# The order of the small products inside the span: one head after the other, or the two heads of a pair in turn

## What was changed

The function takes a pair in place of a head and its innermost loop goes over the two heads, so that two products that follow one another lie in different halves of the rows and go to different banks. The 32 products, their operands and their places are the same. Its semaphore is raised once a pair.

```diff
-            dve.wait_ge(m["intra_done"], GH)
+            dve.wait_ge(m["intra_done"], GP)
...
-            def intra(h):
+            def intra(i):
...
-                i, rows = h // 2, slice((h % 2) * GDK, (h % 2 + 1) * GDK)
+
                 for t in range(2):
                     for n in range(NCHUNK):
                         w, at = (n + 1) * QC, i * SPAN + t * P + n * QC
-                        last = mm(ps[0:w, 4 + h % 2, at:at + QC], kd[rows, n, i, t, 0:w],
-                                  q_dec[rows, i, n * QC:(n + 1) * QC], start=True, stop=True,
-                                  skip_group_check=True)
+                        for j in range(2):
+                            rows = slice(j * GDK, (j + 1) * GDK)
+                            last = mm(ps[0:w, 4 + j, at:at + QC], kd[rows, n, i, t, 0:w],
+                                      q_dec[rows, i, n * QC:(n + 1) * QC], start=True, stop=True,
+                                      skip_group_check=True)
                 last.then_inc(m["intra_done"], 1)
...
                 if u in (KT_TILES - 2, KT_TILES - 1):
-                    for h in range(2):
-                        intra(2 * (u - KT_TILES + 2) + h)
+                    intra(u - KT_TILES + 2)
```

## The computation

```python
b = jnp.cumsum(chunks(log_a), axis=3)
q_dec = qc * jnp.exp(b)
k_dec = kc * jnp.exp(-b)
causal = jnp.tril(jnp.ones((GLA_CHUNK, GLA_CHUNK), dtype=bool))
attn = jnp.where(causal, jnp.einsum('bhncd,bhnsd->bhncs', q_dec, k_dec), 0.0)
o_intra = jnp.einsum('bhncs,bhnsv->bhncv', attn, vc)
```

## The kernel as it stood

| | |
|---|---|
| time, median of 3 runs | 680.5 us (678.76 to 683.92) |
| profiled execution: time / span of the slowest core | 681.64 / 679.8 us |
| TensorE matmul busy, weight load busy | 539.6 us (79%), 357.7 us (53%) |
| VectorE, ScalarE, GpSimd busy | 405.3, 294.9, 205.0 us |
| chain that ended last, by engine | TensorE 44%, DMA 35%, VectorE 12%, ScalarE 6% |
| granted TensorE clock, the 8 cores | 0.929 to 0.955 |

### Its profile

One profiled execution on the slowest core, in us unless ns is written; L12 is line 12 of the kernel. 1 busy time (PEld: TensorE's weight loads), 2 busy tenths in 40 slices (PEclk: granted clock), 3 DMA queues, 4 the chain that ended last, 5 costly groups with the idle time before them and its releaser, 6 DMA issues.

```text
span 679.8 us, 7135 instructions; the slowest of 8 cores (667.7 to 679.8 us)
## 1 busy us (share of the span) xinstructions
PE 539.6 (79%) x2446; PEld 357.7 (53%) x2446; DVE 405.3 (60%) x894; ACT 294.9 (43%) x632; POOL 205.0 (30%) x155
## 2 busy tenths in 40 slices
PE   6999999999999946875866876767767766966675
PEld 6998889999888842422423423323323322422144
DVE  4965386353543278738738639648548567554357
ACT  5731635343235535534434543442543544533343
POOL 0000122041005952433433433433333333452111
PEclk8999998799999987998997998997997978989968
DMA  8843143231079899999999999999999999999970
GB/s 239 286 142 134 30 141 101 94 93 64 1 236 316 282 318 330 344 334 342 343 336 338 336 336 346 336 343 336 322 348 337 328 345 331 343 336 328 339 249 31
DMA packets 33494, 178.62 MB, mean 263 GB/s; under 512 B 3745, under 2 KB 10418, under 8 KB 13362
## 3 DMA queue, kind: packets, MB, share of 16 engines
q0 software_dynamic: 18432, 134.23, 58.1%
q1 hardware_dynamic: 14882, 43.81, 20.3%
q10 hardware_dynamic: 144, 0.14, 0.1%
HBM read 177.24 MB, written 0.52 MB: 261 GB/s over the span
## 4 chain that ended last, share of the span: by engine, by line
PE 44%; DMA 35%; DVE 12%; ACT 6%; issue 2%; SPq 0%; DVEq 0%; ACTq 0%; POOLq 0%
DMA x_rows<-in_experts,x_expert 31%; PE ps L1651 12%; PE ps L938 8%; PE ps L947 5%; DVE x_rows L1543 4%; PE ps L966 3%; PE ps L1136 3%; DVE big L194 2%; PE ps L1232 2%; PE ps L1124 2%; DMA m_late_raw<-in_w_chunks 1%; PE ps L1090 1%; PE ps L1102 1%; PE ps L1623 1%; DMA big_raw<-in_xT 1%
## 5 line engine op out<-in xcount | busy, mean ns | idle before, releaser
L1651 PE MATMUL ps<-x_rows,x_diag 128*128 128x512 f32 x508 | 265.7, 653 | 104.3 <-ACT x_diag L1391 104.3
L1543 DVE CUSTOM_DVE_ANT_0 x_rows<-x_rows,xg 128x1024 f32<-128x1024 f32 x128 | 156.0, 1224 | 135.0 <-DMA x_rows<-in_experts,x_expert 134.3
L1349 POOL DMA_INDIRECT x_rows<-in_experts,x_expert x128 | 150.5, 1176 | 246.3 <-PE ps L1651 235.4
L1651 PEld LDWEIGHTS ps<-x_rows,x_diag 128*128 128x128 f32 x508 | 94.3, 204 | 229.7 <-ACT x_diag L1391 155.6
L1382 ACT ACTIVATE x_acts<-x_dots,s_norm 128x1 f32<-128x1 f32 x128 | 37.7, 294 | 213.5 <-DVE x_dots L1543 212.6
L938 PE MATMUL ps<-w_H,big 128*128 128x256 f32 x320 | 65.5, 300 | 0.0
L938 PEld LDWEIGHTS ps<-w_H,big 128*128 128x128 f32 x320 | 54.6, 205 | 0.7 <-issue 0.6
L1391 ACT ACTIVATE x_diag<-s_ident,x_weight 128x128 f32<-128x128 f32 x127 | 51.0, 402 | 4.2
L1623 PE MATMUL ps<-big,hT 128*128 128x256 f32 x152 | 52.4, 428 | 0.2 <-issue 0.2
L938 PE MATMUL ps<-w_L,big 128*128 128x256 f32 x160 | 47.3, 296 | 0.0
L1385 ACT ACTIVATE x_weight<-x_gate,x_acts 128x1 f32<-128x1 f32 x128 | 37.7, 295 | 4.2
(11 more groups left out here) (297 smaller groups left out, 842.1 us busy)
## 6 DMA issues: line engine op xcount, KB each, us to landing
w_L_raw<-in_w_chunks SPq DMA_DIRECT2D x13, 1024.0 KB, 7.1
big_raw<-in_w_chunks SPq DMA_DIRECT2D x8, 1024.0 KB, 10.5
big_raw<-in_xT SPq DMA_DIRECT2D x7, 512.0 KB, 11.7
big_raw<-in_x_before SPq DMA_DIRECT2D x6, 512.0 KB, 4.6
w_H_raw<-in_w_chunks SPq DMA_DIRECT2D x3, 1024.0 KB, 9.4
m_late_raw<-in_w_chunks SPq DMA_DIRECT2D x2, 1024.0 KB, 10.2
x_rows<-in_experts,x_expert POOLq DMA_INDIRECT x128, 13.2
m_k_raw<-in_w_chunks SPq DMA_DIRECT2D x1, 1024.0 KB, 10.2
```

The costliest lines, as they stand in the source:

```text
L1349: nc.gpsimd.indirect_dma_start(rows[i % RING][:], None, a["experts"], bass.IndirectOffsetOnAxis(ap=expert[:, i:i + 1], axis=0))\
L1543: V.tensor_tensor_reduce(out=u, in0=u, in1=xg[:], scale=1.0, scalar=0.0, op0=ALU.mult, op1=ALU.add, accum_out=dots[:, i:i + 1]).then_inc(m ...
L1651: last = mm(ps[:, 4 + half, :], diag[i % DIAG][:], rows[i % RING][:, D + half * BANK:D + (half + 1) * BANK], start=(i == 0), stop=(i == LA ...
```

## Measured

The edit saved 1.1% of the run time.

| | before | after |
|---|---|---|
| time, median | 680.74 us | 673.63 us |
| ratio to the kernel before | | 0.9888, 95% interval 0.9861 to 0.9914 |
| span of the slowest core, profiled execution | 679.8 us | 671.8 us |
| spans of the 8 cores | 667.7 to 679.8 us | 665.1 to 671.8 us |
| TensorE matmul busy, weight load busy (slowest core) | 539.6, 357.7 us | 529.2, 348.2 us |

The change made the kernel 1.1% faster, 7.6 us by the ratio; the medians differ by 7.1 us. The ratio leaves out three slow executions, two of the changed kernel (688.02 and 692.25 us), in which two cores of one die ran at a lower clock (0.90 to 0.91), and one of the kernel before (708.7 us), of which only the time is known.

The account below looks back on a forecast made before the run. The prediction took TensorE as the limit where the change acts, with no gap in the chain of waits; 680.5 - 2.5 for the small products, nothing counted for the clock, gave 678.0 us, range 673.5 to 682.5 us.

Parts of the forecast that it names:

- The products lie on the path and the saving comes through to the end: Both small-product stretches lie on the path; the experts' stage behind begins as much earlier, so all 2.5 us arrives.
- The load into one half of the rows goes on beside the matmul in the other: In the small products, load and matmul overlap across halves: about 95 ns a record, 64 records save 39 ns each, 2.5 us.
- The 134 ns: Time a record over the two small-product stretches, 8.57 us (4.49 and 4.08) of a span of 679.8.
- the 4.3 us that the prediction gave as the most: Upper bound for the small products: about 4.3 us saved if the two heads run side by side in full.
- The load alone may set the pace: Lower bound for the small products: nothing saved if the weight load alone sets the pace.
- The clock may save one drop of 2.2 us: Unit behind the first stretch: shorter stretches might save one clock drop, 2.2 us more, or leave it; counted as nothing.
- The chance of faster by over 1%: Whole kernel: chance 0.06, as the two stretches are 1.3% of the time; needs most of it or another clock.

Follow-up runs that it names:

- second comparison: The changed kernel as it is, run once more beside the kernel before on the same chip: 674.25 us beside 682.35, ratio 0.9876 (0.9835 to 0.9917).

## Afterwards

### Why the prediction was wrong in its size

The main cause, outright: the change takes 3.5 us of small products off every core, because the two heads of a pair now run side by side (a stretch of 32 records took 3.63 us at full clock and takes 1.86), and it makes the stretches of small products so short that the granted clock no longer falls from 1.00 to 0.50 in and behind them (it did on three of eight cores before and on none after), which is worth another 3.6 us (2.1 to 5.1) on the slowest core. The sum is 7.1 us; 7.6 and, in a second comparison, 8.5 us were measured, with intervals of 5.9 to 9.5 and 5.7 to 11.3 us.

The prediction was 678.0 us, within 673.5 to 682.5. By the ratio the change is 7.6 us, about three times the forecast 2.5 us, and the median of 673.63 us lies 0.1 us inside the lower end, with 673.02 and 673.17 us of other executions below it.

- *The products lie on the path and the saving comes through to the end.* Right. The stretch from the experts' first gather to the end was 434.0 us before and 434.6 us after on the slowest core; what the mixer saved arrived.
- *The load into one half of the rows goes on beside the matmul in the other; 134 ns a record become 95, 2.5 us.* The mechanism was right as far as it went, and the term too small. All of one half's work runs beside the other's, loads beside loads too. The pace became 58 ns, and a weight load (144 ns in the median) and a matmul (243 ns) took as long as on the full-clock cores before: nothing in them is faster, the two heads' records start 6 or 7 ns apart. The 134 ns was itself wrong as a base, as it was read on a core whose clock had fallen; at full clock it is 113 ns. So the term is 64 x (113 - 58) = 3.5 us. On the slowest core the two stretches went from 8.57 to 3.72 us, 4.9 us less and beyond the 4.3 us that the prediction gave as the most, since part of that was the clock. The Trainium skill, in "TensorE: Matmul & The Clock Gate", section "The mechanism" of the part on packing small matmuls, says that a weight load overlaps matmuls in flight where the row groups differ, with starts about 4 ns apart. The trace agrees on the overlap, and its starts are 6 or 7 ns apart. The prediction took 39 ns off a record, where the halving of its 134 ns would be 67.
- *The load alone may set the pace, and then nothing is gained.* Within one half the pace does go by the load: the four records of one width start 32, 59, 85 and 112 ns apart for 32, 64, 96 and 128 columns, always with 32 moving ones. But the loads of the two halves overlap each other, with starts 6 ns apart, so this did not stand in the way.
- *The clock may save one drop of 2.2 us; nothing is counted for it.* This is the step that failed. The prediction had the rows for it, a granted clock of 0.76 in the stretch and 0.55 behind it, with 5.12 us in place of 2.87, and it gave no reason for leaving it at nothing. It priced one unit and left out the second stretch and the 48 records behind it (8.45 us in place of 5.94). On that core the fall cost 5.9 us in all. With the heads' products split into four stretches of 1.82 us, and nothing else gained, the clock stayed at full on all 8 cores and the kernel was 3.6 us faster. The fall to half comes with longer stretches: counted by core over the profiled executions, with 1.8 to 1.9 us it came on none of 24, with 2.96 us (one half of the rows, products of one width next to each other) on 11 of 16, with 3.63 us on 3 of 8, with 7.3 us or more on 16 of 16. Small products do it whichever rows they use: gone through four times over in both halves, 7.44 us at full clock, they brought it on all 8 cores.
- *Only the slowest core was read.* The time is that of the slowest of eight, and a core whose clock falls is likely to become that one: the three whose clock fell were the three longest (674.8, 675.7 and 679.8 us). Over the timed executions that took part in the comparisons, the spans of the cores averaged 674.2 us before, 671.8 with the stretches split and 668.2 after, and the longest one 679.9, 675.9 and 672.0. The step from split to changed, 3.6 us on the mean, is the 3.5 us of the products; that from before to split is 2.4 us on the mean and 4.0 us on the slowest. The profiled execution of the kernel before accounts for part of the 2.4 only: its three falls come to 13.2 us, 1.7 on the mean of eight cores. Whether falls were more frequent in the other executions is not shown, as they left no trace.
- *The chance of faster by over 1% was given as 0.06,* with the reason that it would need most of the two stretches or a different clock far behind them. It took a large part of the stretches and a different clock in and right behind them, and both came from one change, since shorter stretches are what kept the clock. They should have been taken as one event.

Not settled: why a fall came on three cores of eight with 3.63 us and on eleven of sixteen with 2.96 us. So at these lengths the length alone doesn't tell whether the clock falls. With so few executions this may be chance, and no run was spent on it. Nor was it tried to let the two halves write one bank, or to put products of one width next to each other and the halves in turn at once.

### What to carry to other kernels

Products of 64 rows cost half as much here (58 ns a record in place of 113) once two that follow one another lay in different halves of the rows and wrote different banks; look for heads that are already laid out that way, as here, and change only the order. Keep stretches of small products short, with full-size products between them, as with 1.8 to 1.9 us here: where a stretch lies at a few microseconds, look at the clock and at the units behind it on every core, not at the stretch on one. And if widths differ, put equal ones next to each other: that alone took a stretch from 3.63 to 2.96 us here.

### What the runs showed of the hardware

- A half-height record with its weight load costs 113 ns on average in a mixed order of 32 to 128 columns, and two of them in different halves cost about that together, 116 ns: 32 records in 3.63 us became 32 in 1.86 us.
- A change of the stationary width costs 90 ns more than a step within the width before it where it goes from 32 columns to 64, from 64 to 96 or from 128 to 32 (starts 122, 149 and 202 ns apart, with 32, 59 and 112 ns within the width before), and nothing from 96 to 128 (85 ns, as within 96). The step behind it is 20 ns longer.
- Which bank is written makes no difference to the pace in one half of the rows: the two orders, with one bank and with two, agree to 1 ns.
- TensorE's granted clock fell to half without any idle time of the engine: 0.50 from 118 to 121 us, busy for 3.00 of 3.00 us with small products, in the long stretch that began at 112.4.
